# Three weight slabs beside each other while the input arrives, instead of two

**Trace summary.** The page is one execution under the profiler, slowest core; times in us unless marked ns, Lnnn a source line. Parts: engine busy times, 40 slices in busy tenths (PEclk is TensorE's granted clock), DMA queues, the critical chain, the costliest instruction groups (busy, mean ns, idle before and its releaser), DMA issues.

```text
span 416.8 us, 4656 instructions; the slowest of 8 cores (414.7 to 416.8 us)
## 1 busy us (share of the span) xinstructions
PE 405.4 (97%) x1910; PEld 335.0 (80%) x1910; DVE 230.1 (55%) x243; ACT 246.6 (59%) x229; POOL 56.3 (14%) x99
## 2 busy tenths in 40 slices
PE   8999999999999999999999989989999999999994
PEld 7887888888888888888888768878888888888673
DVE  2797986495696239457145141542515639364762
ACT  4694679556995387792467827474576317206611
POOL 0003680020020101002401112012000100000000
PEclk9999999999999999999999999999999999999998
DMA  7974929558259467525798996867935318726201
GB/s 207 322 233 156 191 52 227 133 102 300 58 87 215 148 151 168 127 58 109 208 189 242 220 260 163 226 112 216 246 83 151 66 36 253 252 103 205 98 0 50
DMA packets 11109, 66.94 MB, mean 161 GB/s; under 512 B 1616, under 2 KB 1616, under 8 KB 4944
## 3 DMA queue, kind: packets, MB, share of 16 engines
q0 software_dynamic: 7488, 50.33, 50.4%
q1 hardware_dynamic: 3456, 16.30, 12.4%
q10 hardware_dynamic: 144, 0.00, 0.0%
HBM read 66.11 MB, written 0.52 MB: 160 GB/s over the span
## 4 chain that ended last, share of the span: by engine, by line
PE 88%; DMA 9%; ACT 1%; issue 1%; DVE 0%; DVEq 0%; SPq 0%; ACTq 0%
PE prod L1328 29%; PE prod L1340 21%; PE mix L1389 10%; PE mix L1340 7%; PE prod L1275 6%; DMA hi<-pairs 5%; PE prod L1521 4%; DMA lo<-pairs 3%; PE mix L1328 3%; PE prod L1516 2%; PE prod L1414 2%; PE mix L1427 1%; DMA R<-xT 1%; PE mix L1405 1%; PE mix L1398 1%
## 5 line engine op out<-in xcount | busy, mean ns | idle before, releaser
L1328 PE MATMUL prod<-xh,hi 128*128 128x512 f32 x208 | 81.3, 391 | 0.0
L1328 PE MATMUL prod<-xh,lo 128*128 128x512 f32 x208 | 81.0, 389 | 0.0
L1328 PE MATMUL prod<-xl,hi 128*128 128x512 f32 x208 | 80.9, 389 | 0.0
L562 ACT ACTIVATE lo<-hi 128x2048 fp32r<-128x2048 f32 x22 | 41.8, 1908 | 43.6 <-DMA hi<-pairs 43.6
L1340 PE MATMUL prod<-hi,xh 128*128 128x512 f32 x128 | 50.5, 394 | 0.0
L1340 PE MATMUL prod<-lo,xh 128*128 128x512 f32 x128 | 49.9, 390 | 0.0
L1340 PE MATMUL prod<-hi,xl 128*128 128x512 f32 x128 | 49.8, 389 | 0.0
L1328 PEld LDWEIGHTS prod<-xh,lo 128*128 128x128 f32 x208 | 39.0, 188 | 8.2
L1328 PEld LDWEIGHTS prod<-xh,hi 128*128 128x128 f32 x208 | 39.1, 188 | 8.0
L1328 PEld LDWEIGHTS prod<-xl,hi 128*128 128x128 f32 x208 | 39.1, 188 | 8.0
L419 POOL DMA_DIRECT2D lo<-pairs x22 | 19.0, 881 | 130.5 <-ACT lo L562 130.5
(11 more groups left out here) (236 smaller groups left out, 727.7 us busy)
## 6 DMA issues: line engine op xcount, KB each, us to landing
hi<-pairs POOLq DMA_DIRECT2D x22, 1024.0 KB, 8.1
lo<-pairs POOLq DMA_DIRECT2D x22, 1024.0 KB, 9.7
WO<-w_out SPq DMA_DIRECT2D x4, 2048.0 KB, 10.7
gwh<-gates POOLq DMA_DIRECT2D x4, 512.0 KB, 8.5
gwl<-gates POOLq DMA_DIRECT2D x4, 512.0 KB, 6.1
raw<-pairs SPq DMA_DIRECT2D x3, 512.0 KB, 16.3
XC<-xT SPq DMA_DIRECT2D x3, 512.0 KB, 13.0
I<-xT SPq DMA_DIRECT2D x2, 512.0 KB, 8.6
```

Source lines behind the costliest of these rows:

```text
L562: A(lo[i][:], hi[i][:], ACT.Copy, scale=-1.0).then_inc(minus_high, 1)
L1328: ins = M(product(g)[:, half * HALF:(half + 1) * HALF], w[:, i % 2, k], u[:, half, k], start=(first and k == 0), stop=(last and k == KD - 1))
```

**Timings so far.**

- time, median of 3 runs: 420.02 us (419.76 to 420.17)
- profiled execution: its own time: 418.54 us
- profiled execution: span, slowest core (5): 416.8 us
- spans of the 8 cores: 414.7 to 416.8 us
- TensorE busy, core 5: 405.4 us (97%)
- VectorE busy: 230.1 us (55%)
- ScalarE busy: 246.6 us (59%)

**Computes.**

```python
u = rmsnorm(h, pre_norm_w[layer])                 # h: 1024 tokens x 1024
p = jnp.einsum('bsd,de->bse', u, w_in[layer])     # w_in: 1024 x 6144
lru_x, lru_gate, q, f_raw, v, hgrn_gate = jnp.split(p, split_at, axis=-1)
xc = causal_depthwise_conv(lru_x, conv_w[layer], conv_b[layer])
y_lru = rg_lru(xc, ...) * jax.nn.silu(lru_gate)
...
o = hgrn2_chunked(heads(silu(q)), heads(1.0 - f), heads(v), heads(jnp.log(f)))
y_hgrn = rmsnorm(o, ...) * jax.nn.silu(hgrn_gate)
y = jnp.einsum('bsm,md->bsd', concatenate([y_lru, y_hgrn], axis=-1), w_out[layer])
h = h + rmsnorm(y, post_norm_w[layer])
```

**Patch.** The first three slabs share each arriving tile. Their weights come in five runs: one for each of the first four tiles, one for the last four; the fourth slab's weights follow behind the input. The first two input tiles come in halves, not the first alone. The squares are made and added between the roundings, two tiles behind them. The row sums stand behind the sixth tile's products, and the negated copy of the first gate weights behind the norm's factor.

```diff
-PIECES = [slice(0, 2), slice(2, 4), slice(4, 8)]
+PIECES = [slice(0, 1), slice(1, 2), slice(2, 3), slice(3, 4), slice(4, 8)]
+BESIDE = 3
+CUT_X = 2
...
                 load_piece(0)
-                for h in range(2):
...
+                load_x(0)
+                load_piece(1)
                 load_x(1)
-                load_piece(1)
+                load_piece(2)
                 load_x(2)
+                load_piece(3)
                 load_x(3)
-                load_piece(2)
+                load_piece(4)
                 for k in range(4, KD):
                     load_x(k)
-                load_half(0)
-                load_half(1)
+                load_fourth()
...
                 def high_piece(i):
                     act.wait_ge(piece_landed[i], 16)
-                    A(hi[0][:, :, PIECES[i]], piece_view(raw, i), ACT.Copy).then_inc(piece_high, 1)
+                    A(hi[0][:, :, PIECES[i]], piece_view(raw, i)[:, 0:2], ACT.Copy).then_inc(piece_high, 1)
+                    A(hi[1][:, 0, PIECES[i]], piece_view(raw, i)[:, 2], ACT.Copy).then_inc(piece_high, 1)
...
-                x_part(0)
-                x_part(1)
-                high_piece(1)
-                x_part(2)
-                x_part(3)
-                high_piece(2)
-                for k in range(4, KD):
+                for k in range(KD):
                     x_part(k)
-                square(0)
-                square(1)
-                high_half(0)
-                for k in range(2, KD):
-                    square(k)
-                high_half(1)
+                    for i, piece in enumerate(PIECES):
+                        if piece.start == k + 1:
+                            high_piece(i)
+                    if k > 1:
+                        square(k - 2)
+                square(KD - 2)
+                square(KD - 1)
+                high_fourth()
...
-                minus_part("G", 0)
                 act.wait_ge(square_sums_done, 1)
...
+                minus_part("G", 0)
                 first_tap(0)
...
-                        if k in (1, 3):
-                            low_piece((k + 1) // 2)
-                add_squares(1)
-                low_half(0)
-                for k in range(2, KD):
-                    add_squares(k)
-                low_half(1)
+                    for i, piece in enumerate(PIECES):
+                        if piece.start == k + 1:
+                            low_piece(i)
+                    if k > 2:
+                        add_squares(k - 2)
+                add_squares(KD - 2)
+                add_squares(KD - 1)
+                low_fourth()
...
+                    for k in range(KD - 1):
+                        piece_at(k, piece_high)
+                        for n, halves in enumerate([(0,), (1,)] if k < CUT_X else [(0, 1)]):
+                            pe.wait_ge(x_high, x_parts(k, n))
+                            for part in range(2):
+                                if part:
+                                    piece_at(k, piece_low)
+                                for j in range(BESIDE):
+                                    for half in halves:
+                                        first_product(j, k, half, first(j)[part], xh)
+                            pe.wait_ge(x_low, x_parts(k, n))
+                            for j in range(BESIDE):
+                                for half in halves:
+                                    first_product(j, k, half, first(j)[0], xl)
+                        if k == KD - 3:
+                            square_sums()
...
-                            if g == 2 and half == 0 and k == KD - 2:
-                                square_sums()
...
                     if b < NB - 1:
-                        slab("X", 2 * b + 2)
+                        if b:
+                            slab("X", 2 * b + 2)
                         slab("X", 2 * b + 3)
```

More of the change, by code:

```diff
@@ L115, in build @@
             with ExitStack() as first:
-                raw = sb("raw", [P, 2 * D], c=first)
-                raw1 = sb("raw1", [P, 2 * D], c=first)
+                raw = sb("raw", [P, 4 * D], c=first)
             hi, lo = [None] * SLOTS, [None] * SLOTS
@@ L219, in build @@
         x_landed = [sem(f"x_landed{k}") for k in range(KD)]
-        x_late_landed = sem("x_late_landed")
-        half_landed = [sem(f"half_landed{i}") for i in range(2)]
+        x_late_landed = [sem(f"x_late_landed{k}") for k in range(CUT_X)]
+        fourth_landed = sem("fourth_landed")
         piece_landed = [sem(f"piece_landed{i}") for i in range(len(PIECES))]
@@ L236, in build @@
         piece_high, piece_low = sems("piece_high piece_low")
-        half_high, half_low = sems("half_high half_low")
+        fourth_high, fourth_low = sems("fourth_high fourth_low")
         minus_high, prod_done = sems("minus_high prod_done")
@@ L279, in piece_view, with fourth_view, x_parts @@
             k = PIECES[i]
-            return t_[:, 2 * P * k.start:2 * P * k.stop].rearrange("p (s k c) -> p s k c", s=2, c=P)
+            return t_[:, BESIDE * P * k.start:BESIDE * P * k.stop].rearrange("p (s k c) -> p s k c", s=BESIDE, c=P)
+        def fourth_view(t_):
+            return t_[:, BESIDE * D:].rearrange("p (k c) -> p k c", c=P)
+        def x_parts(k, h):
+            return 2 * k + h + 1 if k < CUT_X else k + CUT_X + 1
         def xs(i):
@@ L330, in _, with block @@
             def _(sp):
-                def block(table, cs):
-                    flat = table.rearrange("p c -> (p c)")
+                def block(flat, cs):
                     return flat[P * cs.start:P * cs.stop].rearrange("(p c) -> p c", p=P)
+                first_weights = pairs[0:2].rearrange("n p c -> (n p c)")
                 def load_piece(i):
                     k = PIECES[i]
-                    cs = slice(2 * P * k.start, 2 * P * k.stop)
-                    sp.dma_start(raw[:, cs], block(pairs[0], cs)).then_inc(piece_landed[i], 16)
@@ L341, in load_half, with load_fourth @@
-                def load_half(s):
-                    cs = slice(s * D, (s + 1) * D)
-                    sp.dma_start(raw1[:, cs], pairs[1][:, cs]).then_inc(half_landed[s], 16)
-                def load_x(k):
-                    sp.dma_start(stage[k][:], xT[k]).then_inc(x_landed[k], 16)
+                    cs = slice(BESIDE * P * k.start, BESIDE * P * k.stop)
+                    sp.dma_start(raw[:, cs], block(first_weights, cs)).then_inc(piece_landed[i], 16)
+                def load_fourth():
+                    cs = slice(BESIDE * D, 4 * D)
+                    sp.dma_start(raw[:, cs], block(first_weights, cs)).then_inc(fourth_landed, 16)
@@ L348, in _ @@
+                def load_x(k):
+                    if k >= CUT_X:
+                        sp.dma_start(stage[k][:], xT[k]).then_inc(x_landed[k], 16)
+                        return
+                    for h in range(2):
+                        cs = slice(h * HALF, (h + 1) * HALF)
+                        sp.dma_start(stage[k][:, cs], block(xT[k].rearrange("p c -> (p c)"), cs)).then_inc((x_landed, x_late_landed)[h][k], 16)
                 load_piece(0)
-                for h in range(2):
-                    cs = slice(h * HALF, (h + 1) * HALF)
-                    sp.dma_start(stage[0][:, cs], block(xT[0], cs)).then_inc((x_landed[0], x_late_landed)[h], 16)
+                load_x(0)
@@ L406, in high_part @@
                         if n == SLOTS - 1:
-                            pool.wait_ge(piece_low, len(PIECES))
-                            pool.wait_ge(half_low, 2)
+                            pool.wait_ge(piece_low, 2 * len(PIECES))
+                            pool.wait_ge(fourth_low, 1)
                         elif n >= SLOTS:
@@ L652, in high_piece, with high_fourth @@
                     act.wait_ge(piece_landed[i], 16)
-                    A(hi[0][:, :, PIECES[i]], piece_view(raw, i), ACT.Copy).then_inc(piece_high, 1)
[L655 to L658, removed]
+                    A(hi[0][:, :, PIECES[i]], piece_view(raw, i)[:, 0:2], ACT.Copy).then_inc(piece_high, 1)
+                    A(hi[1][:, 0, PIECES[i]], piece_view(raw, i)[:, 2], ACT.Copy).then_inc(piece_high, 1)
+                def high_fourth():
+                    act.wait_ge(fourth_landed, 16)
+                    A(hi[1][:, 1], fourth_view(raw), ACT.Copy).then_inc(fourth_high, 1)
                 def x_part(k):
                     act.wait_ge(x_landed[k], 16)
[L662 to L665, removed]
+                    if k < CUT_X:
+                        A(xh[:, 0, k], stage[k][:, 0:HALF], ACT.Copy, scale=pnw[:, k:k + 1]).then_inc(x_high, 1)
+                        act.wait_ge(x_late_landed[k], 16)
+                        A(xh[:, 1, k], stage[k][:, HALF:], ACT.Copy, scale=pnw[:, k:k + 1]).then_inc(x_high, 1)
                     else:
@@ L1029, in low_piece, with low_fourth @@
                 def low_piece(i):
-                    dve.wait_ge(piece_high, i + 1)
                     k = PIECES[i]
```

(61 more changed lines are left out.)

**Effect.** About level: a run takes 0.49% more time than it did.

The changed kernel took 422.13 us (median of 4 runs, 421.28 to 422.65) against 420.00 us: ratio 1.0049, 95% interval 1.0030 to 1.0068. It is slower by half a per cent. The profiled execution took 422.43 us, its slowest core (6) a span of 420.7 us.

What follows compares the result with a forecast made beforehand. TensorE was taken to bound this stretch: core 2 between -1.4 and +0.6 us, core 5 about -0.2, the slowest core counting, so some 0.3 us off 420.00. Forecast 419.7 us, range 418.5 to 420.8.

Steps and rivals of the forecast that it cites:

- three slabs abreast fill TensorE's waits for the input: First input tiles: each arriving tile carries 18 matmuls instead of 12; on core 2 six extra fill 1.4 us of waits.
- VectorE's additions end at 32.5 to 33 us: Squares before the row sums: subtraction near 17.4 us, then 15.6 us of VectorE work in all, ending at 32.5 to 33.
- a fast core waits up to 2 us, but core 5 not at all: At the row sums: TensorE arrives near 31 us on core 2, near 33 us on core 5.
- Its own terms: Core 5's arrival at the row sums: start at 6.5 us, ten matmuls at 0.45, 98 at 0.23, given as near 33.
- the wait is paid back one for one: At the row sums: core 2 pays back up to 2 us, ending between -1.4 and +0.6 us; core 5 pays none.
- the convolution, begun later, stays off TensorE's path: VectorE's convolution begins about 1 us later; slack ahead of the gate products (51.9 against 54.0 us) covers that.
- The strongest way to the other side: Additions 2 us later than reckoned, all cores wait, convolution slips into the gate products: 421.3 us; slower given 0.12.
- the rivals: Follow-up alternatives, no chance given: three slabs cost by themselves; early sums cost without a wait; idle time alone counts, not clock.

**Why the prediction was wrong.**

The prediction was 419.7 us, within 0.2% as the likeliest; it came out at 422.13 us, half a per cent slower. The main cause: the row sums of the squares were put behind the sixth tile's products, where TensorE arrives 1.7 to 3.0 us before VectorE has added the squares; it stands idle on every core, and on five of eight cores the granted clock falls to 0.50, in the wait or up to half a microsecond behind it, and stays low until 37 to 39 us. With the sums one tile later and nothing else altered, the kernel took 0.9977 of the time before (0.9960 to 0.9995) instead of 1.0049. So the placing costs about 0.72%, or 3.0 us, and the rest of the change gives about 1 us (0.2 to 1.7 by the interval). By the quotients of the medians it is 2.6 us and 0.5 us.

Point by point:

- *That three slabs abreast fill TensorE's waits for the input.* Right. On core 2 the second tile's products begin at 10.57 us with 18 matmuls done, where before they began at 10.56 us with 12.
- *That VectorE's additions end at 32.5 to 33 us,* from a rounding that starts 1.6 us later and 15.6 us of VectorE's work behind it. Nearly right: within 0.3 us of 33.0 on six cores (32.99 us on core 6), about 0.9 and 1.4 us late on two. The rounding began at 16.95 us there, later than the reckoned 16.3, but VectorE's instructions followed each other more closely than their durations add up to.
- *That a fast core waits up to 2 us, but core 5 not at all, since it begins at half pace and reaches the sums at 33 us.* (Its own terms, 6.5 us, ten matmuls at 0.45 and 98 at 0.23, add up to 33.5.) This is the first step that failed. The half pace belonged to one execution, not to the core. In the profile after, core 5 runs its first products at full pace, is through at 31.0 us and waits 2.3 us. The slowest core of one profile was taken for the one that would set the time, and its slack for slack of the kernel. The kernel before already told otherwise: there core 5 reached the sums 1.4 us after the last addition, but cores 0, 1 and 4 had no slack at all.
- *That the wait is paid back one for one, so that a fast core ends between 1.4 us ahead and 0.6 us behind.* This is the second, and the one that carried the time beyond 420.8 us. The term for the clock was missing. Where the clock held, the gate products, the next stage on TensorE, came 0.7 to 1.5 us later than before, which is the wait less the 1 us or so that the rest of the change gives: there the wait was paid one for one. Where it fell, they came 2.1 to 4.3 us later. From the start of the row sums to the gate products the cores that kept the clock took 21.1 to 21.2 us, four of those that lost it 22.7 to 22.9 and core 6 24.2, so the fall costs 1.5 to 1.7 us there, 3.0 on core 6, beside waits of 2.3 to 3.0 us. With eight throwaway matmuls in the wait the sums began no earlier, but the clock held, and the ratio was 1.0004 (0.9986 to 1.0021). In the kernel's time that puts some 0.45% (1.9 us) on the clock and, from there to 0.9977, some 0.27% (1.1 us) on the wait itself. The interval of 1.0004 overlaps that of 0.9977, and at the gates the wait is mostly the longer of the two, so which of them costs more is not shown. That both cost time is: at the gates the filled wait still left them 2.4 us behind those of the kernel with the sums one tile later.
- *That the convolution, begun later, stays off TensorE's path.* Right: no core waited for it ahead of the gate products, only 0.2 to 0.3 us for ScalarE at most between them.
- *The strongest way to the other side, all cores waiting at the sums, 421.3 us.* It named the right wait and nearly the right time, but by luck: its reason, VectorE 2 us late, did not come about on any core, and it did not price the clock.

The fall of the clock came with idle time, in the rows: on core 6 the granted clock was 1.00 from 28 to 32 us, the last 1.8 us of it idle; 0.61 from 32 to 34 us, in the first half of which the idle time goes on; and 0.50 in the two fully busy windows behind it. The Trainium skill, in TensorE: Matmul & The Clock Gate, section "HAM oscillation — how this bites in real kernels", describes the same pattern: work, a wait for data, then the next work starts cold. By that rule the wait's price goes on after the wait ends, and the trace agrees: four row-sum matmuls took 3.78 us on core 6 and 1.98 us on core 2, whose clock held. The waits in the Trainium skill's example last about 3 to 5 us; here waits of 2.0 to 3.0 us were enough, and the measurement decides.

Three further runs bear on the rivals. The kernel before with only its row sums moved 12 matmuls earlier took 1.0054 of its time (1.0036 to 1.0073), so the three slabs aren't needed for the loss. The changed kernel with four of the seven additions cut to 64 columns, the sums left behind tile six, took 0.9966 (0.9936 to 0.9995), so the place itself isn't enough. (That kernel leaves out part of the sum of squares; its last addition ended 2 us earlier.) And the changed kernel measured once more took 1.0050 (1.0021 to 1.0079).

What stays open: which of the remaining parts (the slabs, the smaller runs of weights, the order of squares and gate negation) gives the remaining 0.5 to 1 us was not tried apart. Nor was it settled why some cores keep the clock in a wait as long as that in which others lose it.

**What to carry to other kernels.**

When a step that gathers another engine's results is moved ahead in a dense TensorE stream, lay the producer's last end beside TensorE's arrival on every core, and go by the one with the least slack, not by the slowest. Put it behind the later of the two: here one tile later turned 0.5% slower into 0.2% faster. A wait of 2 to 3 us in dense matmuls can cost well over its length, because the clock may fall in it or just behind it: the four matmuls behind it took 3.78 us instead of 1.98, and the next ones were slow too. And a slow start in one profiled execution is no slack to count on.

**What the runs showed of the hardware.**

- The clock fell in single waits of 2.0 to 3.0 us in the middle of dense work, or up to 1 us behind them (with the kernel before and its sums moved earlier, core 0 waited until 35.93 us and the clock was 1.00 until 36.5 us), but not with all of them: of the waits of 2.0 to 2.4 us at the sums of the changed kernel, cores 1 and 5 lost it and core 0 kept it in one profile, cores 1, 3 and 7 lost it and cores 4, 5 and 6 kept it in the other. In the kernel before, core 2 kept 1.00, and its pace, through a wait of 2.03 us; with that kernel's row sums moved earlier, core 7 kept it through 2.8 us.
- On core 5 before, matmuls began at half pace until about 10.7 us while the granted clock was told as 1.00 for that stretch (a pair took 1.05 us; pairs at full pace took 0.62). For the first products the matmuls' own spacing says more than the clock's row.
- Useless matmuls in a wait can pay: eight of them, 1.8 us of work, took the ratio from 1.0049 (1.0030 to 1.0068) to 1.0004 (0.9986 to 1.0021).
